# One exp instruction for both key tiles of a pair, over four PSUM banks

## The diff under test

In all chunks but the first, the two exp instructions of a pair of key tiles become one, `exp2`, over banks 0 to 3. It stands in the list where the first of the two stood, waits for the scores of the second key tile, and writes all 2048 columns of the pair's place in the ring. Both exp steps that later steps ask for are mapped to it, so the next pair's two scores, which take banks 0, 1 and 2, 3, both wait for it.

```diff
         for i in range(nslot):
-            if i < 128:
+            if i < 128 and g == 0:
                 put("exp", 128 * g + i, b=2 * (i % 2))
+            elif i < 128 and i % 2 == 0:
+                put("exp2", 64 * g + i // 2)
+                for u in range(2):
+                    od.value[("exp", 128 * g + i + u)] = od.value[("exp2", 64 * g + i // 2)]
             run_events()
...
+                elif kind == "exp2":
+                    gp, = key
+                    s = gp // 256
+                    if gp % 256 == 0:
+                        for tg in range(4):
+                            act.wait_ge(*after("h_out", s, tg))
+                    if gp % NPAIR == NPAIR - 1 and gp < 256 * s + NPAIR:
+                        act.wait_ge(*after("qm1", s, NP - 1))
+                        act.wait_ge(*after("qm2", s, NP - 1))
+                    act.wait_ge(*after("pv", gp - NPAIR))
+                    act.activation(out=ovb(plo(gp), 2048).rearrange("p (m u c) -> p u m c", m=2, u=2), in_=pall[:, 0:4, :].rearrange("p (u m) c -> p u m c", u=2),
+                                   func=AF.Exp, scale=0.125)._wait_ge(*after("score", 2 * gp + 1)).then_inc(S["exp2"], 1)
```

## The program it belongs to

```python
def diff_attention(q, k, v, lam):
    def block(qblk):
        s = jnp.einsum('bhqd,bhkd->bhqk', qblk, k, preferred_element_type=jnp.float32) * scale
        p = jax.nn.softmax(s, axis=-1).reshape(B, N_HEADS, 2, Q_BLOCK, S)
        a = p[:, :, 0] - lam * p[:, :, 1]
        return jnp.einsum('bhqk,bhkd->bhqd', a.astype(v.dtype), v)

def encoder_layer(x, ...):
    h = rmsnorm(x, g_mix)
    q, k, v, f = jnp.split(h @ w_in, ...)       # q, k: 16 maps of 64; v: 8 heads of 128
    ...                                         # norm and rotary of q, k
    o = rmsnorm(diff_attention(q, k, v, lam), g_sub) * (1.0 - lambda_init)
    attn_out = o @ w_attn_br
    four_out = real(fft2(f per group)) @ w_four_br
    mixed = gates[:, :, 0] * attn_out + gates[:, :, 1] * four_out
    x = x + mixed @ w_out
    return x + jnp.square(jax.nn.relu(rmsnorm(x, g_mlp) @ w_up)) @ w_down
```

## Baseline

| what | value |
|---|---|
| time, median of two runs | 4501.46 us (4159.81 and 4843.1) |
| the profiled execution: its time, its span | 4155.51 us, 4153.9 us |
| span of the eight cores | 4147.2 to 4153.9 us |
| PE busy | 3954.2 us, 95% |
| ACT busy | 2566.5 us, 62% |
| DVE busy | 2414.6 us, 58% |
| exp, L1183, 1536 of them | 1505.3 us busy |
| score matmuls, L965, 3072 of them | 497.9 us busy, 66.7 us idle before them, 46.1 of it for L1183 |
| chain that ended last | PE 85%, DVE 5%, ACT 4% |

### Profiler output for the unedited kernel

One profiled execution on the slowest core, in us unless ns is written; L12 is line 12 of the kernel. 1 busy time (PEld: TensorE's weight loads), 2 busy tenths in 40 slices (PEclk: granted clock), 3 DMA queues, 4 the chain that ended last, 5 costly groups with the idle time before them and its releaser, 6 DMA issues.

```text
span 4153.9 us, 71411 instructions; the slowest of 8 cores (4147.2 to 4153.9 us)
## 1 busy us (share of the span) xinstructions
PE 3954.2 (95%) x25116; PEld 1734.4 (42%) x25116; DVE 2414.6 (58%) x3831; ACT 2566.5 (62%) x3571; POOL 723.7 (17%) x855
## 2 busy tenths in 40 slices
PE   7976899999999998999999999999999999999999
PEld 3432344444444443444444444444444444444444
DVE  3765465564654676546556465468664755547552
ACT  4468766665765466657666576546666766667630
POOL 0671101011000381110010100048001010010100
PEclk9987999999999999999999999999999999999999
DMA  9899896635435434353453533633435344353353
GB/s 240 153 180 147 166 185 160 200 121 182 146 136 192 157 124 154 138 190 131 138 180 116 203 135 131 218 130 125 164 126 202 125 149 170 123 205 132 111 192 132
DMA packets 204395, 655.13 MB, mean 158 GB/s; under 512 B 16288, under 2 KB 111776, under 8 KB 158368
## 3 DMA queue, kind: packets, MB, share of 16 engines
q1 hardware_dynamic: 150192, 566.68, 40.9%
q0 software_dynamic: 53872, 83.89, 11.1%
HBM read 602.27 MB, written 115.34 MB: 173 GB/s over the span
## 4 chain that ended last, share of the span: by engine, by line
PE 85%; DVE 5%; ACT 4%; DMA 2%; issue 2%; POOL 1%; SPq 0%; ACTq 0%; DVEq 0%; POOLq 0%
PE pall L1084 16%; PE pall L1072 14%; PE pall L965 9%; PE pall L996 8%; PE pall L1007 8%; PE pall L947 6%; PE pall L890 6%; PE pall L976 4%; PE pall L1018 4%; ACT sb_ov L1183 2%; PE pall L1038 2%; PE pall L1061 2%; PE pall L1029 2%; DVE sb_ov L1343 1%; DVE sb_ov L1347 1%
## 5 line engine op out<-in xcount | busy, mean ns | idle before, releaser
L1183 ACT ACTIVATE sb_ov<-pall 128x1024 bf16<-128x1024 f32 x1536 | 1505.3, 1020 | 640.5 <-PE pall L965 639.9
L1084 PE MATMUL pall<-sb_ov 128*128 128x512 bf16 x3072 | 724.1, 380 | 0.0
L1072 PE MATMUL pall<-sb_ov 128*128 128x512 bf16 x2688 | 635.5, 379 | 9.0 <-DVE sb_ov L1393 9.0
L1343 DVE TENSOR_TENSOR sb_ov<-sb_ov 128x1024 bf16<-128x1024 bf16 x768 | 497.5, 689 | 161.5 <-ACT sb_ov L1204 161.5
L965 PE MATMUL pall<-sb_ov 64*128 64x512 bf16 x3072 | 497.9, 392 | 66.7 <-ACT sb_ov L1183 46.1
L1433 POOL TENSOR_TENSOR sb_ov<-sb_ov 128x512 bf16<-128x512 f32 x96 | 99.7, 1039 | 2609.7 <-DVE sb_ov L1354 2609.7
L1347 DVE TENSOR_TENSOR sb_ov<-sb_ov 128x1024 bf16<-128x1024 bf16 x768 | 498.7, 690 | 0.0
L1084 PEld LDWEIGHTS pall<-sb_ov 128*128 128x128 bf16 x3072 | 287.0, 98 | 387.5 <-issue 67.8
L996 PE MATMUL pall<-sb_ov 128*128 128x512 bf16 x1536 | 413.0, 393 | 3.2 <-DVE sb_ov L1347 3.1
L1072 PEld LDWEIGHTS pall<-sb_ov 128*128 128x128 bf16 x2688 | 249.6, 98 | 345.6 <-issue 68.5
L947 PE MATMUL pall<-sb_ov 128*128 128x512 bf16 x1536 | 359.9, 379 | 0.0
(11 more groups left out here) (124 smaller groups left out, 4335.1 us busy)
## 6 DMA issues: line engine op xcount, KB each, us to landing
sb_ov<-wb_up SPq DMA_DIRECT2D x96, 1024.0 KB, 5.1
sb_ov<-wb_down SPq DMA_DIRECT2D x96, 1024.0 KB, 5.8
sb_ov<-k_s SPq DMA_DIRECT2D x96, 512.0 KB, 5.8
sb_ov<-wb_g SPq DMA_DIRECT2D x48, 1024.0 KB, 7.0
sb_ov<-v_s SPq DMA_DIRECT2D x96, 512.0 KB, 4.5
sb_ov<-x SPq DMA_DIRECT2D x48, 512.0 KB, 7.3
sb_ov<-wb_at SPq DMA_DIRECT2D x24, 1024.0 KB, 5.1
sb_ov<-x POOLq DMA_DIRECT2D x12, 2048.0 KB, 12.9
```

The source lines that it names most:

```text
L1072: r = pe.matmul(bank(b), lhsT=ovb(wlo + k * 512 + (f % 4) * 128, 128), rhs=hT(O_H2T)[:, :, k, :], start=k == 0, stop=k == 7)
L1084: r = pe.matmul(bank(b), lhsT=ovb(O_UT + f * 512 + tt * 128, 128), rhs=ovb(wlo + f8 * 512, 512), start=f == 0, stop=f == 31)
L1183: act.activation(out=ovb(lo, 2048).rearrange("p (m u c) -> p m u c", m=2, u=2)[:, :, u, :], in_=pall[:, b:b + 2, :], func=AF.Exp, scale=0. ...
L1343: v.tensor_tensor(out=two, in0=two, in1=ovb(O_C, 512).unsqueeze(1).to_broadcast([128, 2, 512]), op=ALU.mult).then_inc(S["comb1"], 1)
```

## Timing with the edit

The edit cost 1.1% of the run time.

| kernel | time, median | ratio to the kernel before, 95% interval |
|---|---|---|
| before | 4159.7 us | |
| changed | 4207.05 us | 1.0113, 1.01 to 1.0127 |

The change makes the kernel 1.1% slower, about 47 us. Executions in which one half of the chip ran at a lower granted clock are left out of the comparison; one of them is why the table of before had its median at 4501 us.

What follows compares the result with a forecast made beforehand. TensorE was taken to bound the kernel outside the first chunk. Short pairs add 10 to 20 us, the changed order returns part of the waits: net about +8 us on 4156 to 4160, forecast 4166 us, range 4145 to 4200.

Steps and rivals of the forecast that it cites:

- TensorE sets the time: Outside the first chunk TensorE bounds the kernel; in the middle stretch it waited only 3.6 us for exps to free banks.
- the saving on ScalarE: One exp over 2048 columns takes 1.85 us instead of 2.04; some 130 us over 704 pairs, nearly none on the ending path.
- Long pairs lose nothing: In the steady stretch, pairs starting scores every 3.23 us, the long exp ends 0.6 us ahead of the next scores.
- Some 100 short pairs lose: Pairs with only eight fill matmuls beside their scores fall short by 0.1 to 0.2 us, 10 to 20 us in all.
- The strongest way to the other side: Exps late behind relu or norm steps: a fifth of pairs wait 0.6 us, adding 85 us, 4245 us; chance 0.06.
- The changed order on ScalarE returns part of the waits: The second key tile's exp no longer queues behind each head's coefficient chain, returning part of the few waits; no separate size.

## Review

### Why the prediction was wrong

The forecast was 4166 us with a range of 4145 to 4200, and no difference over 2%. Measured were 4207 us, 47 us (1.1%) above the kernel before. A short pair, below, is a pair of key tiles whose scores came less than 2.65 us before the next pair's in the kernel before (132 of 704, those at the chunks' starts not counted), and the long exp is the one instruction over four banks.

The main cause: all four score banks come free only when one late starting, long exp has ended, and in pairs with little other TensorE work that loop is longer than the work. In such a pair TensorE needed 2.37 us from one pair's scores to the next. The loop needs 0.64 us until both scores are made, 1.88 us for the exp and 0.25 us until TensorE goes on, 2.77 us. 88 pairs were at 2.37 us and came to 2.83 us in the mean; 44 at 2.59 us came to 2.78 us; together +49 us on each core. The second cause is the start of each chunk, +14 us in the mean of the cores, and longer pairs gave back 16. With two exps again in the pairs with at most nine matmuls beside their scores and in the first two pairs of each chunk, and the long exp in the other 528 of 704, the time was that of the kernel before (ratio 0.9997, 0.9947 to 1.0047); with the long exp in only those 176, the whole loss was there (1.0115, 1.0058 to 1.0171).

Point by point:

- TensorE sets the time, and the saving on ScalarE is nearly worthless: right. ScalarE was busy 51 us less and the kernel was slower. The size of the saving was wrong, without weight for the time: it was put at 130 us, from 190 ns of fixed cost taken from the durations of single instructions. Two exps in a row took 1.94 us, not 2.04, since their records overlap by 0.1 us, against 1.88 us for one long, some 0.06 us a pair. The Trainium skill, "Perfetto Trace Analysis", section "Optimizing Scalar/DVE Operations", puts ScalarE's data-access overhead on PSUM at about 51 ns an instruction and says that profiled latency is about twice this, as half of it overlaps with the next instruction. The 0.06 us here agree with the 51 ns; the overlap, 0.1 us, is about twice the half that it names.
- Long pairs lose nothing: right. 185 pairs with a period of 3.24 us before took 3.25 us, and the 343 with more went from 4.40 to 4.35 us on the same core.
- Some 100 short pairs lose: right in kind, and near in number (99 waits, 132 short pairs). Wrong in size, and this is the step that failed: the forecast took a loss of 0.1 to 0.2 us for each, 10 to 20 us in all, as 2.6 us of loop against 2.5 us of work; it came to 49 us. The work was 2.37 us, since the durations shown for groups of matmuls (0.60 and 1.90 us) hold the tail of the last matmul, under which the next begins: a pair with twelve fill matmuls takes 3.23 us, and four fewer are 0.86 us less. The loop was 2.77 us, since from the end of an exp to the next score 0.25 us pass, where 0.1 had been assumed with no row for it. The loss is the difference of the two sums, so errors of 0.13 and 0.17 us made it 0.40. The mean of the 88 is 0.46 us, for eleven of them lost 0.8.
- Left out altogether, and the second step that failed: the start of each chunk, where the first long exp begins late, behind the last gate's sigmoid and a table load of 1.28 us. The first score of the second pair waited 1.20 us there, against 0.34 and 0.52 us for the two before; the norm step of the last head went behind the second long exp, 1.8 us later than before, and through DVE's order the Fourier projection waited 13.6 us in ten places instead of 2.9 us in one. With two exps again in the pairs with little work alone, the kernel still took 1.0037 (1.0005 to 1.0069) of the time before, some 10 us by the medians (4171.7 against 4161.8 us); putting two back in the first two pairs of each chunk as well took it to 0.9997 (0.9947 to 1.0047). The two intervals overlap, but the pairs leave no doubt: the first three of the chunks took 5.89 to 6.02 us by core with the former and 5.54 to 5.61 us with the latter, against 5.49 to 5.59 before.
- The strongest way to the other side, a fifth of the pairs waiting 0.6 us because other ScalarE steps stand ahead, for 85 us: met in eleven pairs only. One pair of each chunk had its exp behind a norm step, 1.07 us after its first score instead of 0.65, and took 3.18 us instead of 2.77, 4.5 us in all. In the whole kernel about a seventh of the pairs waited, 0.46 us in the mean.
- The changed order on ScalarE returns part of the waits: right that it returns something, but the other way round: the forecast had the exp queue behind the coefficient chain, and the gain came where the copy of the coefficients, which DVE waits for, no longer has the second tile's exp just ahead of it. By that one pair of each chunk went from 4.84 to 4.02 us, 9 us in all. With two adjacent exps, each on its own scores and banks, this gain is there too, the chunks' starts lose some 6 us, and the time was 1.0011 (0.9979 to 1.0042) of before; so the changed order is not the cause of the loss. The remaining 7 us that longer pairs gave back lie mostly in those that follow a held short pair; why was not taken apart.

Which half of the stricter dependence costs more? With two adjacent exps that free their banks together the ratio was 1.0085 (1.0047 to 1.0124), and with two that both start late but free separately 1.0071 (1.0049 to 1.0093). By the medians (4189.0 and 4191.3 us against 4161.8) that is 27 and 30 us of the 47: each half alone brings more than half of the loss, they are not additive, and the intervals do not rank them. They act at different places. Freed together, the exps hold the next pair's first score (88 pairs at 2.68 us instead of 2.37). Started late, they hold its second score, and the loss is in the longer pairs that follow a short one (4.73 us in the mean instead of 4.57, 19 us in all). The chunks' starts lose 13 to 14 us with either, of which the two adjacent exps alone, freed apart, lose 6.

The Trainium skill, "Perfetto Trace Analysis", section "Optimizing Scalar/DVE Operations", advises grouping "if the engine is saturated", and breaking instructions up where an unsaturated engine causes bubbles on others. ScalarE was busy 62% before and 60% after the change, and two exps in place of the long one in 176 of 704 pairs took the loss away, which agrees with the second. No run here has a saturated ScalarE, so the first is not tested.

### What to carry to other kernels

Joining two instructions that drain a double buffer turns it into a single buffer: compute the loop of fill, drain and restart (here 0.64 + 1.88 + 0.25 us) and hold it against the shortest interval between two uses, not the mean one. Read that interval as the distance between start times in the trace, and read the restart time from a place where the consumer is already seen waiting. The joint form can still stand where the interval is long enough, as in 528 of 704 pairs here. It gained nothing where TensorE sets the time; that it would gain where the draining engine does is not shown by a run. And look at each changed order separately: here it gave 9 us at one place and cost 6 us at another.

### What the runs showed of the hardware

An exp over four PSUM banks (2048 columns) takes 1876 ns, and two back to back over two banks each 1.94 us, although a single one is recorded with 1020 ns: records of neighbours overlap by some 0.1 us. From the recorded end of a long exp to the start of the score that waited for it, 0.25 us passed in 92 of the changed kernel's 99 such waits on core 5 (249 ns the shortest, 250 ns the median, 334 ns the longest). The table load ahead of a chunk's first exp took 1.28 us.
